# Experts' rows weighted on the way out and added by the scatter to an accumulator in memory; diagonal rows loaded with the pairs

## The chip, the cores and the metric

One core of a Trainium2 chip runs the whole program. Its engines work side by side, each through its own list of instructions: PE (TensorE, matrix products into PSUM), DVE (VectorE), ACT (ScalarE), POOL (GpSimd) and SP (SyncE, which here only issues DMAs). ACT and POOL issue DMAs too; all of them run on the same 16 DMA engines. The metric is the time of one execution on the chip in microseconds (us).

## The reference: what is computed

A decoder layer over 1024 tokens of width 1024: a mixer of two branches (a gated delta rule with 8 heads, worked in chunks, and a short gated convolution), its result added to x; then a mixture of 32 experts, of which each token has two; then a last RMSNorm.

```python
def reference(x, c, ...):
    ...
        x = x + gt1 * hybrid_mixer(h, ...)                 # this is x1 below
        h = rmsnorm(x, norm2_g[l]) * (1.0 + sc2) + sh2
        x = x + gt2 * hierarchical_moe(h, ...)
    return rmsnorm(x, normf_g)

def hierarchical_moe(h, ...):
    ...
    top_v, top_i = lax.top_k(e_logits, TOP_K)              # TOP_K = 2 experts of a token
    wts = p_group * jax.nn.softmax(top_v, axis=-1)
    ...
    def expert_block(args):
        xb, e = args
        hid = jax.nn.silu(xb @ w1[e]) * (xb @ w3[e])
        return hid @ w2[e]
    ys = lax.map(expert_block, (xs, block_expert)).reshape(cap, d)
    out = jax.ops.segment_sum(ys * buf_w[:, None], buf_tok, num_segments=m + 1)[:m]
```

## The kernel before

The kernel is written engine by engine, one list per engine, with semaphores between them; the order in a list is fixed by hand, so an instruction that waits holds up everything behind it on its engine. Products in float32 are made of three matmuls: each operand is split into a high part (ACT, a copy that rounds) and a low part (DVE, the operand less its high part).

Stages: the projections and the convolution branch; then, head by head, the delta rule; then the merge and the output projection, in which x1 is formed token tile by token tile (8 tiles of 128 tokens) and stays in SBUF; then the routing; then the experts; then the close.

**Heads.** For each head the inverse of a unit triangular 128x128 matrix per tile is built up from 16x16 diagonal blocks. The inverses of these go to memory (`inv_d`) and come back in three shapes: `pair_second` and `pair_first`, from which DVE makes the blocks beside the diagonal (`pair_inverse`), and `inv_rows`, from which POOL spreads the diagonal blocks into the matrix X by eight products with a mask (L784). SP issues the three loads in `inverse_rows`, the last of them after a wait for DVE's first product. When POOL and DVE are done, `cross_rows` sends the pairs' blocks out and back into X, and PE goes on with X.

**Experts.** Each expert has one block of up to 128 rows; blocks beyond that (`over_blocks`) are provided for and do not occur with these inputs. A block's weights come in six chunks of 1 MB (`load_chunk`, into six buffers `mw_raw`), are split by ACT (`split_hi`) and DVE (`split_lo`) into three buffers, and are used by PE: four chunks for the two products up, two for the product down. POOL gathers the rows of tokens three blocks ahead (`gather`, from `h2_d` into xg). In block b + 1 ACT copies the product of block b from PSUM to `y_sb` (`copy_y`, two buffers), and POOL scatters its rows to `y_d`, where each pair of token and expert has a row (2048 rows). The row numbers come from `ids`: `next_pairs` on DVE copies those of a block to `pair_now`.

**Close.** The weights of the pairs are made by DVE after the last block (`weights`). ACT turns each into a diagonal matrix (16 of them, `turn_w`). SP loads the two rows of each token, 1 MB per tile; PE adds them, weighted, into PSUM; DVE multiplies by `gt2_row` and adds x1; ACT takes the sum of squares and the root; DVE scales into `res`; ACT stores the tile. The trace names gt1_row and gt2_row both gt_row, and `h2_d` h_d.

Of the kernel before, what the change touches and what calls it, by code (L numbers as in the profile page):

```python
# [5 lines left out]
ALU = mybir.AluOpType  # L6
# [6 lines left out]
P = 128  # L13
# [32 lines left out]
def decoder_block(nc, x, c, w_ada, b_ada, norm1_g, w_in, conv_qkv_w, a_log, dt_bias, onorm_g, w_proj_a,  # L46
# [52 lines left out]
    y_d = nc.dram_tensor("y_d", [T * TOP_K, D], F32, kind="Internal").ap()  # L99
# [32 lines left out]
    wts = at("wts", [P, TOP_K, TT])  # L132
    tok_now = at("tok_now", [P, 2], I32)
    pair_now = at("pair_now", [P, 2], I32)
# [262 lines left out]
    y_t = at("y_t", [P, TT, TOP_K, D])  # L397
    assert top[0] <= R2
    top[0] = R2
    turn_w = at("turn_w", [P, TOP_K, TT, P])  # L400
    y_acc = at("y_acc", [P, 2, D])
    y_sq = at("y_sq", [P, D])
    res = at("res", [P, 2, D])
# [4 lines left out]
    with ctx:  # L408
# [114 lines left out]
        first_half_in = sem("first_half_in")  # L523
# [32 lines left out]
        w_turned = sem("w_turned")  # L556
        y_summed = sem("y_summed")
        acc_step = sem("acc_step")
# [4 lines left out]
        R_PREP, R_WEIGHTS, R_WTS = 1, 116, 143  # L563
# [161 lines left out]
        def _(pool):  # L725
# [81 lines left out]
            pool.wait_ge(out_mm, past(2 + 2 * TT))  # L807
            pool.memset(xg[:], 0.0).then_inc(pool_step, 1)
            pool.wait_ge(pool_step, 9 + len(LEVELS))
# [23 lines left out]
            with pool.Fori(0, NE // 2 - 2) as i:  # L833
                gather(2 * i + 3, 1)
                scatter(2 * i, 0)
                gather(2 * i + 4, 0)
                scatter(2 * i + 1, 1)
            gather(NE - 1, 1)
            for b in range(NE - 4, NE):
                scatter(b, b % 2)  # L840

            def over_pool(b, s, j):
                gather(b, s)
                scatter(b, s)
# [3 lines left out]
        def _(sp):  # L848
# [88 lines left out]
            def inverse_rows(h):  # L937
# [8 lines left out]
                sp.wait_ge(base_step, OPS * h + SUB_OPS + 1)  # L946
# [114 lines left out]

            sp.wait_ge(m_lo_done, 2 + KD)
            for n in range(2, TT):
# [3 lines left out]
                load_xr(n)  # L1067

            sp.wait_ge(out_mm, past(2 + 2 * TT))
            for off in range(4):  # L1070
                load_chunk(sp, 0, 0, off, off)

# [27 lines left out]
            for half in range(2):  # L1100
                cols = slice(half * HALF, (half + 1) * HALF)
                sp.dma_start(y_t[:, 0, :, cols], y_d[0:TOP_K * P, cols].rearrange("(p k) d -> p k d", k=TOP_K))\
                    .then_inc((first_half_in, tile_in[0])[half], 16)
            for n in range(1, TT):
# [6 lines left out]
            sp.dma_start(out[0, (TT - 1) * P:TT * P, HALF:], res[:, (TT - 1) % 2, HALF:]).then_inc(res_out[(TT - 1) % 2], 16)  # L1111
# [4 lines left out]
        def _(act):  # L1116
# [329 lines left out]
            def copy_y(s, before, used, bank=5):  # L1446
# [3 lines left out]
                act.activation(y_sb[:, s], ps[:, bank:bank + 2].rearrange("p a d -> p (a d)"), ACT.Copy)\  # L1450
                   .then_inc(y_copied, 1)
# [21 lines left out]
            block_act(0)  # L1473
            with act.Fori(0, NE // 2 - 1) as i:
# [19 lines left out]
            act.wait_ge(r_step, R_WTS)  # L1494
            for n in range(TT):
                for k in range(TOP_K):
                    act.activation(turn_w[:, k, n], ident[:], ACT.Copy, scale=wts[:, k, n:n + 1]).then_inc(w_turned, 1)

# [1402 lines left out]
```

## Time and profile before

| | |
|---|---|
| time, median of 3 runs | 2005.53 us (2003.84 to 2006.78) |
| the profiled execution, its own time | 2005.42 us |
| its span, first to last instruction | 2003.4 us |
| busy in the span: PE, DVE, ACT, POOL | 1940.9, 1346.3, 941.5, 207.4 us |
| mean granted clock of PE, as a share | 0.984 |
| read from HBM, written | 348.50 MB, 49.67 MB |

Busy time is a sum over stages with different limits: DVE is busy 67% of the span but far more of the experts' stage. Times in the trace are us from the start of the span. A row of the timeline gives an instruction's start, its length, and in brackets how long its engine was idle before it and what ended that. "To landing" is the time from a DMA's issue to its completion.

### The profile page before, as it was taken

The numbers are of one execution on the slowest core, as the hardware profiler recorded it, in microseconds if no ns is written. First come the engines' busy times: TensorE is split into PE (matmuls) and PEld (weight loads), VectorE is DVE, ScalarE is ACT, GpSimd is POOL, SyncE is SP. The second block draws the span as 40 slices with busy tenths as digits, with TensorE's granted clock in tenths as the row PEclk, the third lists the DMA queues.
The fourth block names the chain that finished last, engine by engine and source line by source line (L and its number), as shares of the span: only waits on it lengthen the run. The fifth ranks groups of instructions, "written<-read, shape, count | busy, mean of one in ns | idle before, by whom it ended". The sixth has DMA issues, their size and how long they took to land.

```text
span 2003.4 us, 28051 instructions
## 1 busy us (share of the span) xinstructions
PE 1940.9 (97%) x9687; PEld 1616.6 (81%) x9687; DVE 1346.3 (67%) x1786; ACT 941.5 (47%) x1279; POOL 207.4 (10%) x179
## 2 busy tenths in 40 slices
PE   6999999999999999999999999997999999999996
PEld 5788888888888888888888788886888888888882
DVE  6545454111758568577585545667999999999996
ACT  5211111111444525535345243214878887878863
POOL 0000000000110010010100000001222222222210
PEclk7999999999999999999999999997999999999998
DMA  8242423221323222232232659427999999999966
GB/s 315 68 125 74 147 73 106 76 64 62 101 76 81 72 70 80 67 98 67 63 83 72 208 192 307 145 101 294 374 378 381 382 378 387 380 389 384 397 257 255
DMA packets 220504, 382.11 MB, mean 191 GB/s; under 512 B 49909, under 2 KB 162982, under 8 KB 194982
## 3 DMA queue, kind: packets, MB, share of 16 engines
q1 hardware_dynamic: 202566, 333.89, 47.9%
q10 hardware_dynamic: 8672, 30.76, 4.0%
q0 software_dynamic: 9216, 16.80, 2.2%
q8 instruction: 31, 0.51, 0.1%
q14 instruction: 19, 0.16, 0.0%
HBM read 348.50 MB, written 49.67 MB: 199 GB/s over the span
## 4 chain that ended last, share of the span: by engine, by line
PE 61%; issue 25%; DMA 4%; DVE 4%; POOL 3%; ACT 2%; SPq 1%; ACTq 0%; POOLq 0%; DVEq 0%
PE ps L710 25%; PE ps L2775 17%; PE ps L2819 9%; PE ps L2670 4%; PE ps L2761 1%; POOL X L784 1%; POOL decay L777 1%; PE ps L2799 1%; DMA so_lo<-o_lo_d 1%; POOL decay L780 1%; PE ps L2692 1%; DMA ada_sh<-in_w_ada_dram 1%; DMA y_t<-y_d 0%; DMA out_dram<-res 0%; DMA xg<-h_d,tok_now 0%
## 5 line engine op out<-in xcount | busy, mean ns | idle before, releaser
L605 DVE TENSOR_TENSOR mw_lo<-mw_raw,mw_hi 128x2048 fp32r<-128x2048 f32 x192 | 436.8, 2289 | 43.2 <-ACT mw_hi L600 42.9
L710 PE MATMUL ps<-h_hi,w_lo 128*128 128x512 f32 x1152 | 462.0, 401 | 0.5 <-DVE h_lo L1572 0.5
L710 PE MATMUL ps<-h_hi,w_hi 128*128 128x512 f32 x1152 | 449.2, 390 | 0.0
L710 PE MATMUL ps<-h_lo,w_hi 128*128 128x512 f32 x1152 | 448.7, 389 | 0.0
L600 ACT ACTIVATE mw_hi<-mw_raw 128x2048 fp32r<-128x2048 f32 x192 | 368.1, 1919 | 115.3 <-PE ps L2775 66.0
L710 PEld LDWEIGHTS ps<-h_hi,w_hi 128*128 128x128 f32 x1152 | 216.2, 188 | 45.7
L710 PEld LDWEIGHTS ps<-h_hi,w_lo 128*128 128x128 f32 x1152 | 216.8, 188 | 41.0 <-DVE h_lo L1572 0.6
L710 PEld LDWEIGHTS ps<-h_lo,w_hi 128*128 128x128 f32 x1152 | 216.8, 188 | 39.3
L671 DVE TENSOR_TENSOR w_lo<-w_raw,w_hi 128x1024 fp32r<-128x1024 f32 x88 | 107.6, 1223 | 155.4 <-ACT w_hi L666 154.3
L2775 PE MATMUL ps<-mw_hi,xT_lo 128*128 128x512 f32 x512 | 203.5, 397 | 3.2 <-DVE xT_lo L2207 2.4
L2775 PE MATMUL ps<-mw_hi,xT_hi 128*128 128x512 f32 x512 | 200.7, 392 | 0.0
L2775 PE MATMUL ps<-mw_lo,xT_hi 128*128 128x512 f32 x512 | 199.9, 390 | 0.0
L666 ACT ACTIVATE w_hi<-w_raw 128x1024 fp32r<-128x1024 f32 x88 | 91.6, 1051 | 158.4 <-DVE sc_y L1672 76.3
L2775 PEld LDWEIGHTS ps<-mw_hi,xT_lo 128*128 128x128 f32 x512 | 96.5, 189 | 23.3 <-DVE xT_lo L2207 2.9
L2775 PEld LDWEIGHTS ps<-mw_hi,xT_hi 128*128 128x128 f32 x512 | 96.3, 188 | 20.9
L2775 PEld LDWEIGHTS ps<-mw_lo,xT_hi 128*128 128x128 f32 x512 | 96.7, 189 | 19.3
L819 POOL DMA_INDIRECT xg<-h_d,tok_now x32 | 81.2, 2536 | 291.8 <-DVE tok_now L2197 275.1
L2819 PE MATMUL ps<-mw_hi,hidT_lo 128*128 128x512 f32 x248 | 99.2, 400 | 0.0
L2819 PE MATMUL ps<-mw_lo,hidT_hi 128*128 128x512 f32 x248 | 96.7, 390 | 0.0
L2819 PE MATMUL ps<-mw_hi,hidT_hi 128*128 128x512 f32 x248 | 96.6, 390 | 0.0
L1919 DVE SCALAR_TENSOR_TENSOR S<-S,hgate,ps 128x128 f32<-128x128 f32 x48 | 16.7, 348 | 95.1 <-PE ps L2616 95.1
L1707 DVE SCALAR_TENSOR_TENSOR qk<-conv_in,hconv,qk 128x512 f32<-128x512 f32 x96 | 72.1, 751 | 2.9
(402 smaller groups left out, 3044.8 us busy)
## 6 DMA issues: line engine op xcount, KB each, us to landing
mw_raw<-in_w_dram SPq DMA_DIRECT2D x192, 1024.0 KB, 7.7
w_raw<-in_w_in_dram SPq DMA_DIRECT2D x72, 512.0 KB, 4.2
ada_b<-in_w_ada_dram SPq DMA_DIRECT2D x8, 2048.0 KB, 7.9
y_t<-y_d SPq DMA_DIRECT2D x7, 1024.0 KB, 10.5
ada_sc<-in_w_ada_dram SPq DMA_DIRECT2D x4, 1024.0 KB, 8.7
w_raw<-in_w_proj_b_dram SPq DMA_DIRECT2D x8, 512.0 KB, 4.2
merged_b_d<-sc_y ACTq DMA_DIRECT2D x8, 512.0 KB, 2.6
decay<-crow_d SPq DMA_DIRECT2D x8, 512.0 KB, 5.9
```

Of the source, the lines that this page charges most:

```text
L600: act.activation(mw_hi[off % NSPLIT][:], mw_raw[off % NRAW][:], ACT.Copy).then_inc(mw_hi_done, 1)
L605: dve.tensor_tensor(mw_lo[off % NSPLIT][:], mw_raw[off % NRAW][:], mw_hi[off % NSPLIT][:], ALU.subtract).then_inc(mw_lo_done, 1)
L666: act.activation(w_hi[:, t["slot"]], w_raw[:, t["slot"]], ACT.Copy).then_inc(w_hi_done, 1)
L671: dve.tensor_tensor(w_lo[:, t["slot"]], w_raw[:, t["slot"]], w_hi[:, t["slot"]], ALU.subtract).then_inc(w_lo_done, 1)
L710: last = pe.matmul(dst, lhs[:, s, k], rhs[:, k, cols], start=(k == 0 and part == 0), stop=(k == KD - 1 and part == 2))
L777: pool.tensor_tensor(decay[:], decay[:], neg_mask[:, None, :].to_broadcast([P, TT, P]), ALU.add)\
L780: pool.tensor_tensor(decay[:], decay[:], ncum[:, :, bass.ds(h, 1)].to_broadcast([P, TT, P]), ALU.add)\
L819: pool.indirect_dma_start(xg[:, s], None, h2_d, bass.IndirectOffsetOnAxis(tok_now[:, s:s + 1], axis=0), bounds_check=T - 1, oob_is_err=Fal ...
L1707: dve.scalar_tensor_tensor(out=dst[:, lo:hi], in0=src, scalar=w, in1=dst[:, lo:hi], op0=ALU.mult, op1=ALU.add).then_inc(steps, 1)
L2670: last = pe.matmul(ps[:, 2 * s + half], lhs, rhs[:, k, half * HALF:(half + 1) * HALF], start=(k == 0 and part == 0), stop=(k == KD - 1 and ...
L2775: last = pe.matmul(dst, lhs[:, k0 + k], rhs[:, cols], start=(first and k == 0 and part == 0), stop=(final and k == 3 and part == 2))
L2819: last = pe.matmul(ps[:, bank + half], lhs[:, 2 * part + f], rhs[:, cols], start=(part == 0 and f == 0 and n == 0), stop=(part == 1 and f ...
```

## The change

Two things are changed.

The load of `inv_rows` no longer waits for DVE's first pair product: SP issues it right behind `pair_first`. DVE's first pair product waits until it has landed as well.

The experts' rows are weighted before they leave, and the scatter adds them up. `acc_d`, one row per token, begins as x1, which SP stores tile by tile while x1 is being made. DVE makes the pairs' weights before block 0, ACT writes them to memory (`wts_d`) after block 0, and for each block POOL fetches the weights of its rows (`fetch_weights`, into `wt_now`). `copy_y` takes that column as its scale, POOL multiplies `y_sb` by `gt2_row`, waits for the scatter before, and scatters with an add to `acc_d`. At the close SP loads one row per token (512 KB per tile), ACT squares it, DVE scales it in place, and it is stored; PE has no part in the close.

```diff
-    y_d = nc.dram_tensor("y_d", [T * TOP_K, D], F32, kind="Internal").ap()
+    acc_d = nc.dram_tensor("acc_d", [T, D], F32, kind="Internal").ap()
+    wts_d = nc.dram_tensor("wts_d", [T * TOP_K, 1], F32, kind="Internal").ap()
...
-            def scatter(b, s):
+            def fetch_weights(b, s):
-                pool.wait_ge(y_copied, b + 1)
                 pool.wait_ge(pair_ready, b + 1)
                 pool.sem_inc(waits_passed, 1)
-                pool.indirect_dma_start(y_d, bass.IndirectOffsetOnAxis(pair_now[:, s:s + 1], axis=0), y_sb[:, s], None,
-                                        bounds_check=TOP_K * T - 1, oob_is_err=False).then_inc(y_out[s], 16)
+                pool.indirect_dma_start(wt_now[:, s:s + 1], None, wts_d, bass.IndirectOffsetOnAxis(slot_now[:, 0, s:s + 1], axis=0),
+                                        bounds_check=TOP_K * T - 1, oob_is_err=False).then_inc(wt_in[s], 16)
+
+            def scatter(b, s, before):
+                pool.wait_ge(y_copied, b + 1)
+                pool.tensor_tensor(y_sb[:, s], y_sb[:, s], gt2_row[:], ALU.mult).then_inc(y_weighted, 1)
+                wait_from(pool, y_out[1 - s], 16 * before)
+                pool.wait_ge(y_weighted, b + 1)
+                pool.sem_inc(waits_passed, 1)
+                pool.indirect_dma_start(acc_d, bass.IndirectOffsetOnAxis(slot_now[:, 1, s:s + 1], axis=0), y_sb[:, s], None,
+                                        bounds_check=T - 1, oob_is_err=False, compute_op=ALU.add).then_inc(y_out[s], 16)
...
             gather(2, 0)
-            with pool.Fori(0, NE // 2 - 2) as i:
+            pool.wait_ge(acc_in, 16 * (TT + 1))
+            pool.wait_ge(rows_in, 16 * 7)
+            def two_blocks(i):
+                fetch_weights(2 * i, 0)
                 gather(2 * i + 3, 1)
-                scatter(2 * i, 0)
+                scatter(2 * i, 0, i)
+                fetch_weights(2 * i + 1, 1)
                 gather(2 * i + 4, 0)
-                scatter(2 * i + 1, 1)
+                scatter(2 * i + 1, 1, i + 1)
...
-                sp.wait_ge(base_step, OPS * h + SUB_OPS + 1)
                 sp.dma_start(inv_rows[:], inv_d[0].rearrange("t p j -> p t j")).then_inc(base_moved, 16)
...
+            def store_x1(n):
+                sp.dma_start(acc_d[n * P:(n + 1) * P, :], x1[:, n]).then_inc(acc_in, 16)
...
-                sp.dma_start(y_t[:, n].rearrange("p k d -> p (k d)"),
-                             y_d[TOP_K * n * P:TOP_K * (n + 1) * P, :].rearrange("(p k) d -> p (k d)", k=TOP_K))\
-                    .then_inc(tile_in[n % 4], 16)
+                sp.dma_start(y_t[:, n], acc_d[n * P:(n + 1) * P, :]).then_inc(tile_in[n % 4], 16)
...
                 wait_from(act, y_out[s], 16 * before)
-                act.activation(y_sb[:, s], ps[:, bank:bank + 2].rearrange("p a d -> p (a d)"), ACT.Copy)\
-                   .then_inc(y_copied, 1)
+                act.wait_ge(wt_in[s], 16 * (before + 1))
+                act.activation(y_sb[:, s], ps[:, bank:bank + 2].rearrange("p a d -> p (a d)"), ACT.Copy,
+                               scale=wt_now[:, s:s + 1]).then_inc(y_copied, 1)
...
             block_act(0)
+            act.wait_ge(r_step, R_WTS)
+            act.dma_start(wts_d.rearrange("(n p k) o -> p n (k o)", p=P, k=TOP_K), wts[:]).then_inc(acc_in, 16)
...
-                dve.wait_ge(base_moved, moved(h, 144))
+                dve.wait_ge(base_moved, moved(h, 160))
...
             split_lo(dve, 0, 3)
+            weights()
             block_dve(0, 0, 0)
...
-                        dve.tensor_tensor(y_acc[:, s], ps[:, 2 * (n % 4):2 * (n % 4) + 2].rearrange("p b d -> p (b d)"),
-                                          gt2_row[:], ALU.mult).then_inc(acc_step, 1)
-                        dve.wait_ge(acc_step, 2 * n + 3)
-                        dve.tensor_tensor(y_acc[:, s], y_acc[:, s], x1[:, n], ALU.add).then_inc(acc_step, 1)
+                    dve.scalar_tensor_tensor(out=y_t[:, n, cols], in0=y_t[:, n, cols], scalar=stat3[:, 2, n:n + 1],
+                                             in1=nf_row[:, cols], op0=ALU.mult, op1=ALU.mult).then_inc(res_done, 1)
...
-                    for k in range(TOP_K):
-                        last = pe.matmul(ps[:, 2 * (n % 4) + half], turn_w[:, k, n], y_t[:, n, k, cols],
-                                         start=(k == 0), stop=(k == TOP_K - 1))
```

How this moves instructions shows at three places. The first is POOL's loop over blocks (two blocks a turn). Before, it alternates a gather and a scatter:

```order
L819 DMA xg<-h_d,tok_now 128x1024 [waits xT_mm]
L824 REGISTER_ALU
L827 DMA y_d<-y_sb,pair_now 2048x1024 [waits y_copied,pair_ready]
L815 REGISTER_ALU
L817 ISA [waits tok_ready]
```

Now a block has a fetch of weights, the gather, the product and the scatter, each behind the other:

```order
L825 DMA wt_now<-wts_d,slot_now 128x1 [waits pair_ready]
L814 REGISTER_ALU
L816 ISA [waits tok_ready]
L818 DMA xg<-h_d,tok_now 128x1024 [waits xT_mm]
L831 TENSOR_TENSOR y_sb<-y_sb,gt_row 128x1024 [waits y_copied]
L588 REGISTER_ALU
L835 DMA acc_d<-y_sb,slot_now 1024x1024 [waits y_out1,y_weighted]
```

The fetch for a block stands behind the scatter of the block before, and the product stands between ACT's copy of y and the scatter. The second place is SP's list for a head, where the three loads of the inverses stand, before:

```order
L942 DMA pair_second<-inv_d 128x1x64 [waits base_moved]
L944 DMA pair_first<-inv_d 128x1x256
L947 DMA inv_rows<-inv_d 128x8x16 [waits base_step]
L953 DMA cross_d<-pair_cross 128x64 [waits decay_log,base_step]
L957 DMA X<-cross_d 16x8x16 [waits base_moved]
```

and now:

```order
L960 DMA pair_second<-inv_d 128x1x64 [waits base_moved]
L962 DMA pair_first<-inv_d 128x1x256
L964 DMA inv_rows<-inv_d 128x8x16
L970 DMA cross_d<-pair_cross 128x64 [waits decay_log,base_step]
L974 DMA X<-cross_d 16x8x16 [waits base_moved]
```

The order is the same, and inv_rows has lost its wait for DVE (`base_step`). The third place is ACT's list at the close, before (the diagonal matrices, then square, root and store):

```order
L1497 ACTIVATE turn_w<-ident,wts 128x128 x15
L1505 ACTIVATE y_sq,stat_242<-y_acc 128x1024 [waits acc_step]
L1508 ACT_TABLE_LOAD
L1508 ACTIVATE stat_242<-stat_242,eps_col 128x1 [waits x1_squared]
L1505 ACTIVATE y_sq,stat_242<-y_acc 128x1024 [waits acc_step]
```

and now:

```order
L1469 ACTIVATE y_sb<-ps,wt_now 128x1024 [waits wt_in1,y_out1,mw_used]
L1521 ACTIVATE y_sq,stat_240<-y_t 128x1024 [waits tile_in0]
L1524 ACT_TABLE_LOAD
L1524 ACTIVATE stat_240<-stat_240,eps_col 128x1 [waits x1_squared]
L1521 ACTIVATE y_sq,stat_240<-y_t 128x1024 [waits tile_in1]
```

ACT's square waits for the load of a tile (`tile_in`), no longer for DVE's sum (`acc_step`), and the copy of y, at the top, waits for the weights of its rows (`wt_in`).

## Rows read from the trace of the kernel before

**Rows 1.** Windows: busy us (instructions) per engine, PE's clock, DMA share, GB/s

```profile
1500.00:1600.00 100.00, 100.00 (x474) 83.14 (x473) 92.92 (x68) 80.80 (x63) 22.60 (x12) 1.00 0.99 381
```

**Rows 2.** Timeline of one block of experts, DVE, then ACT

```profile
1518.89 4.48 DVE L605 TENSOR_TENSOR mw_lo<-mw_raw,mw_hi 128x2048 fp32r<-128x2048 f32 x2
...
1523.62 2.29 DVE L605 TENSOR_TENSOR mw_lo<-mw_raw,mw_hi 128x2048 fp32r<-128x2048 f32 x1 [0.18 <-ACT mw_hi L600]
...
1520.77 1.01 ACT L1450 ACTIVATE y_sb<-ps 128x1024 f32<-128x1024 f32 x1
```

**Rows 3.** Lines with ns min/median/max, and timeline pieces, POOL beside DVE

```profile
L777 POOL TENSOR_TENSOR decay<-decay,neg_mask x8: 2372/2387/2407, 505.5 to 1058.7; 128x1024 f32<-128x1024 f32 x8
...
L1704 DVE TENSOR_SCALAR qk<-conv_in,hconv x32: 484/487/1261, 509.0 to 1102.7; 128x512 f32<-128x512 f32 x32
...
508.05 1.92 POOL L780 TENSOR_TENSOR decay<-decay,ncum 128x1024 f32<-128x1024 f32 x1 [0.18 <-POOL decay L777]
...
509.00 1.26 DVE L1704 TENSOR_SCALAR qk<-conv_in,hconv 128x512 f32<-128x512 f32 x1 [4.20 <-ACT conv_in L1235]
...
L784 POOL TENSOR_TENSOR X<-inv_rows,sub_mask x64: 452/462/1237, 547.9 to 1116.0; 128x128 f32<-128x128 f32 x64
...
546.74 1.93 DVE L1782 TENSOR_TENSOR pair_prod<-pair_half,pair_first 128x1024 f32<-128x1024 f32 x1
...
547.93 4.19 POOL L784 TENSOR_TENSOR X<-inv_rows,sub_mask 128x128 f32<-128x128 f32 x8 [37.96 <-DMA inv_rows<-inv_d]
```

**Rows 4.** PE's waits from 500 to 1130: us in total, times, longest

```profile
PE ps L2529 <- DMA X<-cross_d: 7.6, 7, 1.6
```

**Rows 5.** Timeline of one head, from the loads of the inverses on

```profile
622.06 0.60 SPq L944 DMA_DIRECT2D pair_first<-inv_d  x1
...
625.20 1.22 DVE L1779 TENSOR_TENSOR pair_prod<-pair_second,pair_raw 128x1024 f32<-128x1024 f32 x1
...
626.45 0.38 SPq L947 DMA_DIRECT2D inv_rows<-inv_d  x1
...
628.89 4.21 POOL L784 TENSOR_TENSOR X<-inv_rows,sub_mask 128x128 f32<-128x128 f32 x8 [49.20 <-DMA inv_rows<-inv_d]
...
633.29 0.35 SPq L953 DMA_DIRECT2D cross_d<-pair_cross  x1
```

**Rows 6.** Timeline of ACT, last split of block 0 and first copy of y

```profile
1403.66 1.92 ACT L600 ACTIVATE mw_hi<-mw_raw 128x2048 fp32r<-128x2048 f32 x1 [0.32 <-PE ps L2775]
...
1414.49 1.00 ACT L1450 ACTIVATE y_sb<-ps 128x1024 f32<-128x1024 f32 x1
```

**Rows 7.** The chain that ended last, at the close: start, us, what

```profile
1949.35 1.03 ACT y_sb L1450
1951.26 4.50 DMA y_d<-y_sb,pair_now
...
1973.69 8.20 DMA out_dram<-res
```

**Rows 8.** The tile y_d: landing of the 32 scatters

```profile
DMA to landing us min/median/max: 3.3/9.4/12.5
```

**Rows 9.** Timeline of the close: POOL, ACT (ACTq its issues), DVE

```profile
1945.82 0.97 POOL L827 DMA_INDIRECT y_d<-y_sb,pair_now  x1 [14.10 <-ACT y_sb L1450]
...
1968.14 1.28 ACT L1508 ACT_TABLE_LOAD   x1
...
1976.21 1.06 ACT L1505 ACTIVATE y_sq<-y_acc 128x1024 f32<-128x1024 f32 x1 [2.44 <-DVE y_acc L2298]
...
1977.61 0.34 ACTq L1501 DMA_DIRECT2D out_dram<-res  x1
...
1999.27 1.42 DVE L2307 SCALAR_TENSOR_TENSOR res<-y_acc,stat,nf_row 128x512 f32<-128x512 f32 x2
```

**Rows 10.** DMA issues of the page: KB each, median us to landing

```profile
mw_raw<-in_w_dram SPq DMA_DIRECT2D x192, 1024.0 KB, 7.7
w_raw<-in_w_in_dram SPq DMA_DIRECT2D x72, 512.0 KB, 4.2
```

More of the change, by code:

```diff
@@ L131, in decoder_block @@
     G_LOG, G_BETA, G_NBETA, G_KBG, G_KDEC, G_LAST = range(6)
-    wts = at("wts", [P, TOP_K, TT])
+    wts = at("wts", [P, TT, TOP_K])
     tok_now = at("tok_now", [P, 2], I32)
-    pair_now = at("pair_now", [P, 2], I32)
+    slot_now = at("slot_now", [P, 2, 2], I32)
+    wt_now = at("wt_now", [P, 2])
     OVER_STEP = 4
@@ L396, in decoder_block @@
     top[0] = R1
-    y_t = at("y_t", [P, TT, TOP_K, D])
+    y_t = at("y_t", [P, TT, D])
     assert top[0] <= R2
     top[0] = R2
-    turn_w = at("turn_w", [P, TOP_K, TT, P])
-    y_acc = at("y_acc", [P, 2, D])
     y_sq = at("y_sq", [P, D])
-    res = at("res", [P, 2, D])
     stat3 = at("stat3", [P, 3, TT])
@@ L554, in decoder_block @@
         y_out = [sem(f"y_out{n}") for n in range(2)]
-        w_turned = sem("w_turned")
-        y_summed = sem("y_summed")
-        acc_step = sem("acc_step")
+        y_weighted = sem("y_weighted")
+        wt_in = [sem(f"wt_in{n}") for n in range(2)]
         res_done = sem("res_done")
         res_out = [sem(f"res_out{n}") for n in range(2)]
-        R_PREP, R_WEIGHTS, R_WTS = 1, 116, 143
+        R_PREP, R_WEIGHTS, R_WTS = 1, 116, 139
         read_step, both_step, rank_step, pos_step, at_step = {}, {}, {}, {}, {}
@@ L807, in _ @@
             pool.wait_ge(out_mm, past(2 + 2 * TT))
+            pool.memset(wt_now[:], 0.0).then_inc(pool_step, 1)
             pool.memset(xg[:], 0.0).then_inc(pool_step, 1)
-            pool.wait_ge(pool_step, 9 + len(LEVELS))
+            pool.wait_ge(pool_step, 10 + len(LEVELS))
             for n in range(2):
@@ L1071, in _ @@
                 load_chunk(sp, 0, 0, off, off)
+            for n in range(TT - 2, TT):
+                sp.wait_ge(x1_done, past(2 + 2 * n + 2))
+                store_x1(n)
             def load_block(b, e_next):
@@ L1099, in _ @@
             sp.wait_ge(xT_mm, 2 * NE + 2 * OVER_STEP * rounds)
[L1100 to L1104, printed above, removed]
+            for n in range(TT):
                 if n >= 4:
                     sp.wait_ge(tile_in[n % 4], tile_arrivals(n - 4))
-                sp.dma_start(y_t[:, n].rearrange("p k d -> p (k d)"),
-                             y_d[TOP_K * n * P:TOP_K * (n + 1) * P, :].rearrange("(p k) d -> p (k d)", k=TOP_K))\
-                    .then_inc(tile_in[n % 4], 16)
+                sp.dma_start(y_t[:, n], acc_d[n * P:(n + 1) * P, :]).then_inc(tile_in[n % 4], 16)
             sp.wait_ge(res_done, TT + 1)
-            sp.dma_start(out[0, (TT - 1) * P:TT * P, HALF:], res[:, (TT - 1) % 2, HALF:]).then_inc(res_out[(TT - 1) % 2], 16)
+            sp.dma_start(out[0, (TT - 1) * P:TT * P, HALF:], y_t[:, TT - 1, HALF:]).then_inc(res_out[(TT - 1) % 2], 16)
             for s in range(2):
@@ L1492, in _ @@
             over_blocks(act, over_act)
-            act.wait_ge(r_step, R_WTS)
-            for n in range(TT):
-                for k in range(TOP_K):
-                    act.activation(turn_w[:, k, n], ident[:], ACT.Copy, scale=wts[:, k, n:n + 1]).then_inc(w_turned, 1)
             def store(n, cols):
                 act.wait_ge(res_done, n + 1)
-                act.dma_start(out[0, n * P:(n + 1) * P, cols], res[:, n % 2, cols]).then_inc(res_out[n % 2], 16)
+                act.dma_start(out[0, n * P:(n + 1) * P, cols], y_t[:, n, cols]).then_inc(res_out[n % 2], 16)
             for n in range(TT):
-                act.wait_ge(acc_step, 2 * n + 4)
-                act.activation(y_sq[:], y_acc[:, n % 2], ACT.Square, accum_out=stat3[:, 0, n:n + 1])\
+                act.wait_ge(tile_in[n % 4], tile_arrivals(n))
+                act.activation(y_sq[:], y_t[:, n], ACT.Square, accum_out=stat3[:, 0, n:n + 1])\
                    .then_inc(x1_squared, 1)
@@ L2261, in _ @@
             over_picks()
-            weights()
             over_table(src)
@@ new lines, in _ @@
+            for n in range(TT):
+                dve.wait_ge(x1_root, TT + n + 1)
+                dve.reciprocal(stat3[:, 2, n:n + 1], stat3[:, 1, n:n + 1]).then_inc(x1_inv, 1)
+                dve.wait_ge(x1_inv, TT + n + 1)
+                for cols in (slice(0, D),) if n < TT - 1 else (slice(0, HALF), slice(HALF, D)):
+                    dve.scalar_tensor_tensor(out=y_t[:, n, cols], in0=y_t[:, n, cols], scalar=stat3[:, 2, n:n + 1],
+                                             in1=nf_row[:, cols], op0=ALU.mult, op1=ALU.mult).then_inc(res_done, 1)
```

63 lines of the change are left out of this document (13 added, 50 removed).

## The prediction

> **What bounds the kernel now.** I read the windows first, then the timeline of one block of the experts' stage, then the waits of PE in the heads' stage, and last the chain that ended last, for the close of the program. In the experts' stage PE is busy all of a hundred us, DVE 92.9 of them, ACT 80.8, and the DMA engines 0.99 at 381 GB/s [rows 1]. The reader should see there that PE is the bound but that DVE has only some 7 us in 100 left, so whatever takes more than that from DVE becomes the pace. One block is 17.71 us: the copy of y stands at 1414.49 and, six blocks on, at 1520.77 [rows 2, 6]. DVE's free time in it is 17.71 x 0.071 = 1.25 us, so its own work is 16.46 us. In the heads' stage PE waits for one thing only, the blocks of X that come back from memory: 7.6 us in seven waits [rows 4]. At the end, the last scatter lands at 1951.26 + 4.50 = 1955.8, and 47.6 us of reading, summing and normalizing follow up to 2003.4 [rows 7].
>
> The sum is made against the profiled execution, 2005.4 us with a span of 2003.4; the median of the runs, 2005.5, is the same within 0.1. A difference under 0.2%, 4 us, I count as no change.
>
> **Term 1, the diagonal rows: -4 us (0 to -7.6).** Now the load of inv_rows is issued at 626.45, after DVE's first pair product, and POOL spreads the rows from 628.89 to 633.10; the pairs go out to memory at 633.29 because of POOL [rows 5]. After, the load follows pair_first's at about 622.7 and, at the 2.4 us it takes now (626.45 to 628.89), lands at 625.1. DVE's wait moves to that load, but DVE starts the product at 625.20 today, so the new wait hides. POOL can finish some 3 us earlier, but its eight products now meet DVE's two, 1.22 and 1.93 us, which also read two tiles of SBUF, and hold each other (term 3). I take 1.5 to 2 us of lead for the X blocks, enough for PE's wait of 1.1 us, and give back half, because DVE, which has no gap in this stretch, is late by up to 0.9 us for the next product. Whole gain 7.6, none 0.
>
> **Term 2, the first weights: +8.5 us once (0 to +19).** ACT writes the weights to memory after block 0, when its last split ends at 1403.66 + 1.92 = 1405.6, and POOL fetches row weights only when that has landed. ACT wants the first ones at 1414.49 [rows 6]. The write has 1024 runs of 8 bytes, 64 per DMA engine, and stands beside full weight loads. A store on that queue took 8.20 us beside loads [rows 7]; a scatter lands after 9.4 in the middle and 3.3 at best [rows 8]. 8.2 + 9.4 from 1405.6 is 1423.2, 8.7 late. Best: 3.3 twice, 1412.2, nothing late. Worst: each run waits its turn behind a weight packet; the store had eight 4 KB runs per engine, and 64 would cost many times its 8.20, until the weight loads run dry. The last of them is issued about 3 us after ACT stops and lands 7.7 later [rows 10]: 1425, some 3 for the rest of the write, 3.3 for the fetch, so 17 to 19 late.
> The Trainium skill (DMA: Bandwidth & Descriptors, Queues, rings and completion order) has each DMA engine change rings only after a whole packet of several descriptors. By that rule 64 small runs are a few turns, and the write costs what the store did: the middle value; no run here shows which.
>
> **Term 3, the product on POOL: +25.5 us (0 to +33).** This is the largest. POOL now multiplies y_sb by gt2_row, 128x1024 with two SBUF inputs; the nearest row, decay plus neg_mask of that size, takes 2.39 us [rows 3]. It starts when the copy of y ends, 1520.77 + 1.00 = 1521.8. DVE is then inside the split that runs to 1523.4, and starts the next at 1523.62 [rows 2]; both read mw_raw and mw_hi. What POOL and DVE do to each other is in [rows 3]. DVE's tensor_scalar at 509.00 ran 1261 ns against 487 in the middle, and ended 0.29 us after POOL's product, which ran from 508.05 to 509.97. The other way round, POOL's first spread at 547.93 began while DVE's product of two SBUF tiles ran to 548.67; the longest spread is 1237 ns against 462, and 547.93 + 1.237 is 0.50 after DVE's end. So one waits for the other's whole instruction. POOL's product therefore starts at 1523.4 and ends at 1525.8, and the split due at 1523.62 waits. DVE's work per block becomes 16.46 + 2.39 = 18.85 us at most. The tensor_scalar had 0.20 us of its 0.49 behind it when POOL ended, and the copy of the indices (0.15) can pass under POOL: 18.5 at least. Both exceed 17.71, so DVE becomes the pace: +0.8 to +1.1 us, I take 0.85, for each of the 30 blocks whose y is copied inside the loop. The row in which POOL came first is of an instruction with one input; read narrowly it leaves the splits free, and the term is 0, the low end.
> The Trainium skill (SBUF — State Buffer, Who interferes with whom) says that a VectorE instruction with two SBUF inputs and a GpSimd one that reads SBUF exclude each other fully, and one with a PSUM input does not take part. By it xT_lo, hid and hidT_lo could run under the product; none of them is DVE's next instruction there, so it too gives 0.8 to 1.1 a block.
>
> **Term 4, the hand-over at the end: +7.5 us (+5 to +11).** Today scatter 30 is issued at 1945.82 [rows 9] and the last copy runs 1949.35 to 1950.4 [rows 7]. After, scatter 30 follows the wait for DVE's last split (about 1 us) and the product: 1949.2, plus 0.97. Only then does POOL issue the fetch for block 31, which lands 3.3 to 4.5 later, about 1954. The copy waits for it: 1955.1. Product 2.39 and the 0.9 between a copy's end and the issue today: 1958.4; landing 4.5: 1962.9 to 1963.3, against 1955.8. Accumulating reads the row first; that is why the range goes to +11.
>
> **Term 5, the end without sums: -24 us (-20 to -26).** PE's 64 matmuls with their y_t rows of 1 MB, two DVE products and sums per tile, and ACT's sixteen turns go. What remains: 0.2 to the first load, 4.2 for 512 KB [rows 10], then ACT's square, root and store issue, 1977.95 - 1976.21 = 1.74 per tile [rows 9], eight times 13.9, one table load 1.28, the last scale 1.42 + 0.2 and, as today from 2000.7 to 2003.4, 2.7 for the last store: 23.9 against 47.6. DVE's share per tile, about 1.5, hides under ACT's.
>
> **At nothing.** Six of the x1 stores (512 KB each) lie under PE's output projection; the last two stand on SP between the first weight loads, which are there well before the first gather lands; without that cover they cost 1 MB at 381 GB/s, 2.8 us. The weights' four small DVE operations, under 1 us, fall where DVE waits for ACT's splits at the start of block 0. The accumulate's extra read, at most what the scatter moves today, is hidden behind the landing time that the loads have spare; rival B is what it costs if not.
>
> Sum: -4 + 8.5 + 25.5 + 7.5 - 24 = +13.5, 2019 us. With term 3 at 24 to 33 and the others at their bounds, 2001 to 2048.
>
> **The rivals.** *A, DVE is not held* (faster). If the splits run on at 2.29 us while POOL multiplies, term 3 is 0 and the sum is -12: 1993 us. It decides when less than 1.25 us of the product falls on DVE, its free time; up to 0.4 us a block over that it is still no loss. For it speaks that no row has a split beside a POOL product. Against: both rows of term 3.
> *B, POOL's chain or the queue becomes the pace* (much slower). From the copy's end POOL waits 1.6 us for the split, multiplies 2.39, issues 0.9 later; the accumulate lands after 9.4 to 12.5 [rows 8], and the next fetch stands behind it on the same queue; the copy takes 1.0. That is 15.3 to 18.4 us, so the fetch ends with DVE or before. If the accumulate and fetch together take 14 us, the chain is 19.9 instead of 17.7, and 30 blocks cost 66: 2060 us. It decides from about 12.7 us of landing. The trace has no accumulate.
> *C, about half of the hold is absorbed* in DVE's gaps: 0.4 a block, 12.5 in all, and the time stays within 4 us of today: 2006.
>
> **How the numbers follow.** Forecast 0.60 (its own range 2006 to 2038, since its terms will not all lie at one end), A 0.17, B 0.12, C 0.11. The time is the forecast's, 2019. The range goes from 1995, which leaves out the larger part of A, to 2044, which leaves out most of B: about 0.2 together. Faster than 2001.4: A and a little of the forecast's low end, 0.19. Within 4 us: most of C, 0.08. Slower: the rest, 0.73.
>
> **What would show it.** Term 3: a split (mw_lo, 2.29 us today) of about 4.4 us, or started late by POOL, once a block, blocks of 18.5 us, and PE waiting for mw_lo. Term 1: no wait of PE for X in the heads. Term 2: one wait of ACT for wt_now in block 1. Term 5: about 24 us from the last landing to the end. The forecast is wrong if blocks stay at 17.7, or if ACT waits for wt_now in every block.

## The result, and the profile after

The changed kernel took 2032.2 us (2028.57 to 2033.04, 4 runs) against 2004.74 for the kernel before on the same chip: a ratio of 1.0127 (1.0111 to 1.0143). The forecast, 2019 us and slower, had the sign and about half of the size. The profiled execution has a span of 2031.3 us, 27.9 more than before.

The windows of the experts' stage come first (columns as in [rows 1]):

```profile
1500.00:1600.00 100.00, 97.31 (x456) 78.97 (x456) 97.77 (x66) 77.52 (x61) 53.62 (x23) 1.00 0.99 363
1600.00:1700.00 100.00, 98.21 (x458) 80.05 (x457) 99.98 (x68) 78.14 (x62) 53.06 (x22) 1.00 1.00 370
1800.00:1900.00 100.00, 95.73 (x450) 78.00 (x449) 97.92 (x65) 76.51 (x60) 52.10 (x22) 1.00 0.98 363
```

PE was full before [rows 1]. Now DVE is full at 99.98 from 1600 to 1700, and from 1800 on neither PE nor DVE is: there a third thing sets the pace. (From 1500 to 1600 DVE is short of full because ACT waited 1.79 us for one block's row weights.) One block, by the timelines of ACT, POOL and DVE:

```profile
1532.78 1.10 ACT L1469 ACTIVATE y_sb<-ps,wt_now 128x1024 f32<-128x1024 f32 x1
...
1551.15 1.09 ACT L1469 ACTIVATE y_sb<-ps,wt_now 128x1024 f32<-128x1024 f32 x1
...
1533.96 3.69 POOL L831 TENSOR_TENSOR y_sb<-y_sb,gt_row 128x1024 f32<-128x1024 f32 x1 [4.22 <-ACT y_sb L1469]
...
1530.91 4.48 DVE L603 TENSOR_TENSOR mw_lo<-mw_raw,mw_hi 128x2048 fp32r<-128x2048 f32 x2
1535.31 2.37 DVE L2217 COPY slot_now<-ids 128x2 int32 x1
1537.59 4.48 DVE L603 TENSOR_TENSOR mw_lo<-mw_raw,mw_hi 128x2048 fp32r<-128x2048 f32 x2
```

A block is 18.37 us, from copy to copy. POOL's product starts at 1533.96 and lasts 3.69 us, where it takes 2.35 undisturbed: it waits until DVE's split ends at 1535.39. DVE's next instruction, a copy of two integers per partition, then lasts 2.37 us, until the product has ended at 1537.65; in block 1, with no product beside it, the same copy took 0.17. Here are that block's row and the rows of ACT and POOL around the first weights:

```profile
1415.35 0.17 DVE L2217 COPY slot_now<-ids 128x2 int32 x1
...
1402.02 0.38 ACTq L1494 DMA_DIRECT2D wts_d<-wts  x1
...
1414.06 2.25 POOL L825 DMA_INDIRECT wt_now<-wts_d,slot_now  x1 [25.06 <-DMA wts_d<-wts]
...
1421.40 1.11 ACT L1469 ACTIVATE y_sb<-ps,wt_now 128x1024 f32<-128x1024 f32 x1 [8.48 <-DMA wt_now<-wts_d,slot_now]
```

The write of the weights was issued at 1402.0, POOL's first fetch waited for its landing until 1414.06, and ACT waited 8.48 us for the fetch. Next, ACT's waits from 1376 to 1700 and then from 1700 to 1960 (us in total, times, longest), and lines of the page on queues and DMA issues:

```profile
ACT mw_hi L598 <- DMA mw_raw<-in_w_dram: 1.4, 2, 1.2
...
ACT mw_hi L598 <- DMA mw_raw<-in_w_dram: 36.0, 28, 2.3
ACT y_sb L1469 <- DMA wt_now<-wts_d,slot_now: 4.4, 1, 4.4
```

```profile
q0 software_dynamic: 10240, 16.82, 3.4%
...
mw_raw<-in_w_dram SPq DMA_DIRECT2D x192, 1024.0 KB, 11.8
...
acc_d<-y_sb,slot_now POOLq DMA_INDIRECT x32, 11.6
```

ACT waited for no weight load in this stage before. Now it does, almost only in the second half, and a load lands after 11.8 us where [rows 10] has 7.7. POOL's queue (q0), 2.2% of the 16 engines' span before, takes 3.4%, and a scatter lands after 11.6 us where [rows 8] has 9.4. At the heads and at the end (PE's wait for X from 500 to 1130; the last copy of y in ACT's timeline; the last scatter and the first load in the chain that ended last):

```profile
PE ps L2520 <- DMA X<-cross_d: 0.3, 1, 0.3
```

```profile
1995.71 1.11 ACT L1469 ACTIVATE y_sb<-ps,wt_now 128x1024 f32<-128x1024 f32 x1 [11.42 <-DMA wt_now<-wts_d,slot_now]
```

```profile
2000.12 6.35 DMA acc_d<-y_sb,slot_now
...
2006.63 3.82 DMA y_t<-acc_d
```

The wait for X is gone [rows 4]; the last scatter lands at 2006.5, and 24.8 us follow, where 47.6 followed before [rows 7].

### The profile page after: what moved, and what is told of

It is laid out like the page before. It is cut to its first block and busy times, and to the rows that moved or that the text cites. A ratio compares the mean times of both kernels' runs of the same rounds, so it can differ in the third digit from the quotient of the medians.

```text
span 2031.3 us, 28014 instructions
## 1 busy us (share of the span) xinstructions
PE 1927.1 (95%) x9613; PEld 1606.6 (79%) x9613; DVE 1382.1 (68%) x1768; ACT 939.6 (46%) x1263; POOL 402.4 (20%) x244
## 5 line engine op out<-in xcount | busy, mean ns | idle before, releaser
L2766 PE MATMUL ps<-mw_hi,xT_lo 128*128 128x512 f32 x512 | 208.9, 408 | 30.6 <-DVE mw_lo L603 28.6
L831 POOL TENSOR_TENSOR y_sb<-y_sb,gt_row 128x1024 f32<-128x1024 f32 x32 | 109.5, 3423 | 163.2 <-ACT y_sb L1469 163.2
L782 POOL TENSOR_TENSOR X<-inv_rows,sub_mask 128x128 f32<-128x128 f32 x64 | 49.2, 804 | 354.0 <-DMA inv_rows<-inv_d 354.0
## 6 DMA issues: line engine op xcount, KB each, us to landing
mw_raw<-in_w_dram SPq DMA_DIRECT2D x192, 1024.0 KB, 11.8
```

The source lines that it names most:

```text
L782: last_spread = pool.tensor_tensor(X[:, t].rearrange("p (m r) -> p m r", r=SUB), inv_rows[:, t, None, :].to_broadcast([P, NSUB, SUB]), sub ...
L831: pool.tensor_tensor(y_sb[:, s], y_sb[:, s], gt2_row[:], ALU.mult).then_inc(y_weighted, 1)
L2766: last = pe.matmul(dst, lhs[:, k0 + k], rhs[:, cols], start=(first and k == 0 and part == 0), stop=(final and k == 3 and part == 2))
```

## The experiments

Two theories. H: the loss in the blocks is POOL's product holding DVE, as the prediction had it. Q: beside that, the scatter that adds loads the DMA engines so much that the weight loads are a second pace, hidden at first by their lead. Each kernel ran beside runs of the kernel before on the same chip.

| kernel | median us | before, there | ratio (interval) |
|---|---|---|---|
| e1 no product | 2022.74 | 2005.57 | 1.0093 (1.0077 to 1.0108) |
| e2 scatter writes | 2025.34 | 2005.57 | 1.0107 (1.0091 to 1.0122) |
| e3 neither | 1997.99 | 2005.57 | 0.9962 (0.9953 to 0.9972) |
| e4 rows only | 2000.95 | 2005.57 | 0.9976 (0.9967 to 0.9986) |
| e5 sooner | 2022.53 | 2005.69 | 1.0073 (1.0052 to 1.0093) |
| e6 factors by DVE, sum complete | 2017.49 | 2005.69 | 1.0062 (1.0041 to 1.0082) |
| e7 product beside PSUM reads | 2004.83 | 2005.69 | 0.9992 (0.9979 to 1.0005) |
| e8 pairs, gt2 in the rows | 1997.43 | 2005.69 | 0.9957 (0.9941 to 0.9973) |
| e9 half of the adds | 1996.26 | 2007.15 | 0.9949 (0.9933 to 0.9964) |
| e10 e8 with eight buffers | 1996.35 | 2007.15 | 0.9952 (0.9940 to 0.9964) |
| e11 weights first | 2018.76 | 2005.94 | 1.0060 (1.0041 to 1.0079) |
| e12 e6 with weights first | 2016.10 | 2005.94 | 1.0046 (1.0029 to 1.0063) |

**e1, the changed kernel without POOL's product.**

```diff
                 pool.wait_ge(y_copied, b + 1)
-                pool.tensor_tensor(y_sb[:, s], y_sb[:, s], gt2_row[:], ALU.mult).then_inc(y_weighted, 1)
...
-                pool.wait_ge(y_weighted, b + 1)
```

> The changed kernel without POOL's product of y_sb and gt2_row, so its rows go out without the factor gt2. Theory H (the loss is DVE's hold by the product): the blocks fall from 18.37 us and more to 17.7, the hand-over at the end loses 2.4, and the time is 1994 to 2002. Theory Q (the accumulating scatter needs so much of the DMA engines that the weights' loads are a second pace of about 18.85 us a block, hidden until their lead is used up near block 16): the blocks begin at 17.7, ACT waits for mw_raw from about the seventh block on, the later blocks stay at 18.8 to 18.9, and the time falls by only 3 to 10 us, to 2022 to 2029.

Measured 2022.74, inside Q's range. The first blocks are 17.7 us, but from the eighth interval on they are mostly 18.3 to 19.8, 19.0 in the mean. ACT's wait from 1376 to 1960 and a window:

```profile
ACT mw_hi L598 <- DMA mw_raw<-in_w_dram: 98.7, 102, 2.7
```

```profile
1800.00:1900.00 100.00, 94.41 (x434) 75.22 (x433) 84.33 (x62) 74.81 (x59) 28.35 (x16) 1.00 0.98 361
```

DVE is at 84 and PE at 94 of 100: both wait for weights that ACT has not got. Taking the product away only let the other pace come out.

**e2, a scatter that writes, and e3, neither product nor add.**

```diff
                 pool.indirect_dma_start(acc_d, ..., y_sb[:, s], None,
-                                        bounds_check=T - 1, oob_is_err=False, compute_op=ALU.add).then_inc(y_out[s], 16)
+                                        bounds_check=T - 1, oob_is_err=False).then_inc(y_out[s], 16)
```

> The changed kernel with the scatter writing its rows in place of adding them, so acc_d keeps one row per token and not the sum. H alone (adding costs nothing): 2029 to 2034, as the changed kernel. Q: ACT no longer waits for mw_raw, all blocks stand at 18.37 us, DVE's pace under the hold, and the time is 2014 to 2022.

> The changed kernel without POOL's product and with a scatter that writes in place of adding, so both the factor gt2 and the sum over a token's rows are left out. H and Q both: blocks of 17.7 us as before, and 1992 to 1999, below the kernel before, because the rows and the close still gain. If the blocks stay over 18 us a third thing holds them (the fetch of the weights, or ACT's copy with a scale), and the time is over 2005.

e2 took 2025.34, some 3 us over the expected range; its profiled execution, with 2021.14 the shortest of four that went up to 2028.66, is inside it, and what the others spent more is not shown. ACT never waits for a weight load in its blocks, and almost every one is 18.36 to 18.40 us with DVE full; below are a window of e2 and the line of the page on its queue. e3 took 1997.99, as expected, with PE full at 17.71 us a block; its window is the third fence.

```profile
1700.00:1800.00 100.00, 97.85 (x459) 79.45 (x458) 99.98 (x66) 77.42 (x61) 56.99 (x23) 1.00 0.97 366
```

```profile
q0 software_dynamic: 10240, 16.82, 2.2%
```

```profile
1700.00:1800.00 100.00, 100.00 (x474) 83.12 (x473) 93.02 (x69) 81.20 (x62) 37.49 (x18) 1.00 0.99 384
```

So by the medians the product by itself costs 27 us (2025.34 - 1997.99), and the add by itself 25 (2022.74 - 1997.99). Together they cost 34 (2032.2 - 1997.99), and not 52: one lies largely under the other. The spans of the profiled executions give 23, 21 and 35. The fetch of weights and ACT's copy with a scale, which e3 keeps, leave the block at 17.71.

**e4, the kernel before with the diagonal rows' load alone.**

```diff
-                sp.wait_ge(base_step, OPS * h + SUB_OPS + 1)
                 sp.dma_start(inv_rows[:], ...)
...
-                dve.wait_ge(base_moved, moved(h, 144))
+                dve.wait_ge(base_moved, moved(h, 160))
```

> The kernel before with the load of the diagonal rows put with the pairs and nothing else. The step of the prediction as the changed kernel's trace shows it: PE's waits for X in the heads go from 7.6 us to under 1 and the program is 4 to 5.5 us shorter, 1999 to 2001. Rival: the lead is given back where POOL's spreads and DVE's products meet, and the time is within 2 us of before.

Measured 4.6 us faster (2005.57 - 2000.95). PE's waits for X in the heads:

```profile
PE ps L2528 <- DMA X<-cross_d: 0.3, 1, 0.3
```

**e5, the weights sooner, and e11, the same with the x1 stores left in place.** e11 is e5 without its first two pieces.

```diff
-            for n in range(TT - 2, TT):
-                sp.wait_ge(x1_done, past(2 + 2 * n + 2))
-                store_x1(n)
...
             load_block(0, 1)
+            for n in range(TT - 2, TT):
+                ...
...
-            block_act(0)
             act.wait_ge(r_step, R_WTS)
             act.dma_start(wts_d.rearrange("(n p k) o -> p n (k o)", p=P, k=TOP_K), wts[:]).then_inc(acc_in, 16)
+            block_act(0)
...
                 pool.tensor_tensor(y_sb[:, s], y_sb[:, s], gt2_row[:], ALU.mult).then_inc(y_weighted, 1)
+                if ahead:
+                    fetch_weights(b + 1, 1 - s)
```

> The changed kernel with its weights sooner: wts_d is written before block 0's work on ACT, each block's fetch is issued ahead of the scatter before it (so the fetches of blocks 28 and 31 too), and the last two x1 stores stand behind the first ten weight loads. The waits these take away are 8.5 us in block 1, about 4.4 in block 28, about 4 at the hand-over to block 31 and 2.5 at the first gather, 19 in all. If each lies on the path: 2012 to 2016. If the loads of the weights are the pace anyway (Q) and only used the stalls to catch up: 5 to 10 us are won, 2022 to 2027.

> As e5, but the last two x1 stores stay ahead of the second batch of weight loads, as in the changed kernel: in e5 they landed 24 us after their issue and held the first fetch for 23 us. ACT's wait in block 1 (8.5 us in the changed kernel, 5.75 in e5) goes to 0 to 1. If that wait lies on the path: the first copy of y stands near 1413 and the whole is 8 to 14 us below the changed kernel, 2018 to 2024, some 3 below e5. If the loads take it back: 2023 to 2028, within 2 us of e5.

e5 took 2022.53, inside Q's range, but it spoiled itself as a test: the moved x1 stores stood behind ten weight loads, and the first fetch, which waits for them too, came only 3 us sooner (1411.0, in the changed kernel 1414.06). By the tile wt_now, what POOL waited for:

```profile
DMA acc_d<-x: 23.1, 1
```

In e11 ACT doesn't wait for weights in block 1, the first copy of y stands at 1415.50 (1421.40 in the changed kernel), and the time is 2018.76, inside its range and 13 us below the changed kernel by the medians. The stalls for weights were on the path. But the later blocks are mostly still 18.9 to 19.1, and ACT waits longer for weight loads than in the changed kernel, where it waits 37.2 us; that a stall had given the loads time to catch up would explain it:

```profile
ACT mw_hi L598 <- DMA mw_raw<-in_w_dram: 58.2, 52, 1.8
```

**e6 and e12, both factors applied by DVE from PSUM.** e6 is e5 with this, e12 is e11 with this; the sum over a token's rows is complete.

```diff
+            def weigh_y(s, before, used, bank=5):
+                ...
+                dve.scalar_tensor_tensor(out=y_sb[:, s], in0=ps[:, bank:bank + 2].rearrange("p a d -> p (a d)"),
+                                         scalar=wt_now[:, s:s + 1], in1=gt2_row[:], op0=ALU.mult,
+                                         op1=ALU.mult).then_inc(y_copied, 1)
...
                 next_pairs(b, s, half)
+                weigh_y(1 - s, half if s else half - 1, PER * b + 4)
```

> As e5, and the factors wt and gt2 are both applied by one scalar_tensor_tensor of DVE that reads y from PSUM, in place of ACT's copy and POOL's product; the sum is complete. DVE's own work per block would be about 16.2 + 1.25 = 17.4 us. Q: the blocks begin at 17.7 to 17.9, the adding scatter then makes the loads the pace at 18.9 to 19.3 a block from about the eighth on, and the time is the 2022.7 of the kernel without the product less the stalls, 2005 to 2012, no gain over before. H alone: 17.7 to 17.9 throughout, 1985 to 1992.

> The kernel with both factors applied by DVE from PSUM, with the x1 stores where the changed kernel has them; the sum is complete. It has no product of POOL and no late weights left, so it shows what adding in memory costs by itself: blocks of 17.7 us that pass to 18.7 to 19.2 once the loads' lead is used up, and 2013 to 2019, still above the kernel before by 0.4 to 0.7 per cent. If the late weights were what used up the lead: blocks under 18.2 and below 2005.

e6 took 2017.49, above the 2005 to 2012 I expected by Q: I had taken the stalls off in full, though the loads seem to use them to catch up. e12 hit its range at 2016.10. Its blocks are 17.7 for the first five intervals and then mostly 18.4 to 19.3. The first row is e12's wait of ACT from 1376 to 1975, then a window, then the landing of the weight loads:

```profile
ACT mw_hi L598 <- DMA mw_raw<-in_w_dram: 127.1, 114, 2.1
```

```profile
1700.00:1800.00 100.00, 97.83 (x452) 78.26 (x451) 93.08 (x71) 71.36 (x55) 31.55 (x16) 1.00 1.00 359
```

```profile
mw_raw<-in_w_dram SPq DMA_DIRECT2D x192, 1024.0 KB, 14.1
```

With nothing held on DVE and no late weights, adding in memory still ends 0.46% above the kernel before. From 1440 to 1940 POOL waits for the landing of the scatter before in none of the changed kernel, e1 and e12: the loads themselves come late, landing after 14.1 us in e12.

**e7, POOL's product where DVE reads PSUM.** It starts from e3 and has this ahead of each gather:

```diff
+            def beside(b):
+                pool.wait_ge(xT_hi_done, 2 * b + 5)
+                pool.tensor_tensor(nf_row[:], nf_row[:], gt2_row[:], ALU.mult).then_inc(y_weighted, 1)
+                pool.wait_ge(y_weighted, b + 1)
```

> The kernel without product and without adding (its factor gt2 and the sum left out), plus one product of POOL per block of the same size and form on rows that the blocks don't use (nf_row by gt2_row, so the last factor is wrong too), started where DVE's next instructions read PSUM (xT_lo and hid, 2.3 us together). If POOL's product holds only DVE instructions that read nothing but SBUF: blocks of 17.7 us, 1996 to 2001. If it holds any DVE instruction: xT_lo or hid of over 2.5 us once a block, blocks of about 18.3 us and 2015 to 2026, as with the product beside the splits.

The timelines of DVE and POOL:

```profile
1612.48 2.29 DVE L603 TENSOR_TENSOR mw_lo<-mw_raw,mw_hi 128x2048 fp32r<-128x2048 f32 x1 [0.36 <-ACT mw_hi L598]
1614.69 1.28 DVE L2229 TENSOR_TENSOR xT_lo<-ps,xT_hi 128x512 fp32r<-128x512 f32 x2
1615.88 1.10 DVE L2237 TENSOR_TENSOR hid<-ps,gate_act 128x512 f32<-128x512 f32 x1
1616.82 4.58 DVE L603 TENSOR_TENSOR mw_lo<-mw_raw,mw_hi 128x2048 fp32r<-128x2048 f32 x2
...
1613.02 4.03 POOL L844 TENSOR_TENSOR nf_row<-nf_row,gt_row 128x1024 f32<-128x1024 f32 x1 [5.93 <-ACT xT_hi L1457]
```

POOL's product waits for the split that runs to 1614.77 and ends at 1617.05. In that time xT_lo and hid take their usual 1.28 and 1.10 us; only the pair of splits behind them is 0.1 longer. So operations that read PSUM were not held. DVE's idle time from 1440 to 1900 is the same in e7 and in e3 (33.2 us before its splits), and PE waits for no split there. The blocks are still 17.89 us in the mean and the time 2004.83, some 4 us over the range expected. The gather, which now stands behind the product on POOL, accounts for it as far as the trace goes. From 1440 to 1900 PE waits for xg in five blocks, 1.7 us in all, and its loading of stationary operands (PEld) stands idle at the line that reads xg, where e3 has neither:

```profile
PEld ps L2758 <- issue: 6.6, 13, 0.9
```

The profile names no releaser for these 6.6 us, so that they too are the gather is likely and not shown. One gather is issued at 1564.42 in e7 and its rows are used from 1574.80 on, 10.4 us later; in e3 15.0 us lie between (1557.65 to 1572.63).

**e8, the pairs kernel with gt2 in the rows, and e10, with eight buffers of res.** e8 is e4 with gt2 applied as y leaves PSUM and taken out of the close.

```diff
+                dve.tensor_tensor(y_sb[:, s], ps[:, bank:bank + 2].rearrange("p a d -> p (a d)"), gt2_row[:],
+                                  ALU.mult).then_inc(y_copied, 1)
...
-                                          gt2_row[:], ALU.mult).then_inc(acc_step, 1)
-                        dve.wait_ge(acc_step, 2 * n + 3)
-                        dve.tensor_tensor(y_acc[:, s], y_acc[:, s], x1[:, n], ALU.add).then_inc(acc_step, 1)
+                                          x1[:, n], ALU.add).then_inc(acc_step, 2)
```

> The kernel before with the diagonal rows' load, and with gt2 applied to each y row by DVE from PSUM in place of ACT's copy; nothing is added in memory, and the close keeps its sums by PE but DVE has one operation less per tile (3.7 to 2.5 us). If DVE's 16.2 + 1.2 = 17.4 us fit under PE's 17.71: blocks stay at 17.7, the close falls from 47.6 to 38 to 41, and the time is 1991 to 1996. If the product makes a split late on DVE: PE waits for mw_lo each block, 17.9 or more, and the gain of the close is given back, 1998 to 2006.

```diff
-    res = at("res", [P, 2, D])
+    res = at("res", [P, TT, D])
...
-                    if m >= 2:
-                        dve.wait_ge(res_out[m % 2], 16 * (m // 2))
```

> The pairs kernel with gt2 in the rows, with eight buffers of res in place of two, so DVE's last scale waits for no store. In its profile DVE waited 3.2 us for a store of 8.6 us once in the close and had 2.7 us per tile after it. If that wait is on the path: 2 to 3.5 us less, 1993.5 to 1996 against 1997.4. If PE's sums or the loads set the close: within 1 us of 1997.4.

e8 took 1997.43, 8.3 us below the kernel before there, a little above its range. A window of e8:

```profile
1700.00:1800.00 100.00, 100.00 (x476) 83.23 (x475) 97.79 (x75) 76.13 (x58) 32.29 (x12) 1.00 1.00 385
```

DVE is at 98, PE still at 100, the block at 17.71: the product of 1.22 us fits. e10 took 1996.35, 1.1 us less where 2 to 3.5 were expected if the wait lay on the path, and its ratio of 0.9952 against 0.9957 is no difference. The wait for a store was under PE's sums, which now set the close (the chain of e10):

```profile
1963.05 24.29 PE ps L2860 x56
```

Both are faster than the kernel before and the changed one.

**e9, half of the adds.** It starts from e6.

```diff
-                                        bounds_check=T - 1, oob_is_err=False, compute_op=ALU.add).then_inc(y_out[s], 16)
+                                        bounds_check=T - 1, oob_is_err=False,
+                                        **(dict(compute_op=ALU.add) if s == 0 else {})).then_inc(y_out[s], 16)
```

> The kernel with the product by DVE from PSUM, but only the even blocks' scatters add their rows; the odd ones write them, so the sum is not complete. With all blocks adding the blocks stood at about 19.0 us and with none at 17.7, PE's pace. Q, a load on the DMA engines in proportion to the rows added: the mean block falls to 18.1 to 18.5, and the time is 1997 to 2006 against 2017.5. If the loss is one of order or of a threshold (a wait that any adding scatter brings): blocks of 18.8 or more stay, and 2012 or more.

Measured 1996.26, just under Q's range. The blocks stay at 17.7 for eleven intervals and are 18.46 in the mean from the fifteenth to the twenty-ninth (0.75 over PE's pace, where e12 has 1.2 to 1.3). POOL's queue and ACT's wait:

```profile
q0 software_dynamic: 10240, 16.82, 2.8%
```

```profile
ACT mw_hi L598 <- DMA mw_raw<-in_w_dram: 75.6, 70, 2.2
```

2.2, 2.8 and 3.4% for no, half and all adds: the load on the DMA engines grows with the rows added, and no threshold shows in it. The time does not grow in step (21 us lie between half and all); that the loads' lead hides the first part would account for it.

## Why the prediction was right or wrong, step by step

The 27.9 us of the two spans, by the prediction's steps:

| step | forecast | measured |
|---|---|---|
| heads | -4 | -4.9 |
| last x1 stores ("at nothing") | 0 | +3.3 |
| first weights | +8.5 | +8.5 |
| hold by the product | +25.5 | +19.8 |
| the add's read ("at nothing"), with what is left over | 0 | +8.2 |
| fetch of block 28 (not foreseen) | - | +4.4 |
| hand-over at the end | +7.5 | +11.4 |
| close | -24 | -22.8 |

How each is read: the heads by the last products of the routing, at 1366.84 before and 1361.92 after. The x1 stores by block 0's last split, only 1.66 us earlier than in [rows 6], so 3.3 are lost between; 2.5 of them are the first gather's landing (1374.15 - 1363.49 = 10.7, before 8.1), which the prediction priced at 2.8 without cover. Where the two stores are moved behind the loads (e5, e6, e9), the third gather is issued 21.2 to 21.8 us after the first, against 24.5 in the changed kernel and 20.5 before. The hold is 30 blocks of 18.37 - 17.71. From the first copy to the last there are 39.45 us more than before; less the hold, less the 7.1 by which the last interval grew (12.54 against 5.44), 12.5 are left: 4.4 for the weights of block 28 and 8.2 otherwise. The same sum for e2, which doesn't add, leaves 1.6, so some 6.5 of the 8.2 are the add's; they fall where ACT waits for loads. The hand-over is those 7.1 and 4.3 more from the last copy to the landing (10.8 against 6.4).

**The hold** is the mechanism that the prediction named, and e2 against e3 shows it alone. Two things in it were off. The instruction held is the copy of the indices, which the prediction let pass under POOL, and not the split. And DVE's own work is 18.37 - 2.2 = 16.2 us, not 16.46, since instructions that follow each other at once overlap by 0.1 (two splits 4.48, one 2.29); hence 0.66 a block and not 0.85. Rival A is out by e2 against e3, and the 0.4 a block of C is too little. The Trainium skill (SBUF — State Buffer, Who interferes with whom) lists a VectorE copy, in its two-port modes, among the operations that contend with GpSimd, and a lock that holds for a whole instruction; the 2.37 us agree with both, and e7's 1.28 and 1.10 us with its exemption of instructions that have at most one input in SBUF, outside those modes.

**The add's read is the step that failed.** The prediction said that it "is hidden behind the landing time that the loads have spare". Landing time was spare, but it does not follow that the DMA engines were, at 0.99 busy before [rows 1]. Each block's loads fell a little further behind, the six buffers hid it for some fifteen blocks, and then ACT waited. As an estimate, the loads' own pace is e12's 18.97 us a block: behind blocks of 18.37 they lose 0.6 a block and last fifteen blocks, behind e12's 17.71 they lose 1.26 and last five, which is one lead of 6 to 9 us.

Rival B had the queue as a pace, but by the landing of one scatter, over 12.7 us; the scatters landed after 11.6 in the median and 12.4 at most, just below that, and the pace came from the weight loads in another queue. That the scatter's landing was no pace in the changed kernel shows in its blocks of 18.37 and in POOL, which never waited for one. Beside blocks 1, 28 and 31 ACT waited for a fetch of row weights twice, 2.0 us together.

In the changed kernel the add costs only some 7 us (2032.2 - 2025.34) because DVE's hold slows the blocks to 18.37; without the hold it costs 25 (e1 against e3). The range held the result partly by luck: the hold came out 5.7 us smaller than forecast and hid most of the add, so that a forecast with the add priced by itself and the hold added to it would have been too high. The Trainium skill (Collectives: The Full Stack, The bandwidth ceiling: the fold count and why AG ≠ RS ≠ AR) says of a ReduceScatter that its add needs two source reads on the same ring and that it so runs at half the rate of an AllGather, which copies. A scatter is another case, but the 2.2, 2.8 and 3.4% agree: gathers and scatters move the same 2048 rows, so an estimate gives the plain scatters half of the 2.2%, and adding takes these 1.1 to 2.3%, about twice.

**First weights, heads and close** came within 2 us of the forecast. For the first weights that is luck in part: the write was issued as block 0's last split began and not when it ended, and landed after 11.2 us and not 8.2, and the fetch took 7.3 (1414.06 to 1421.40) and not 9.4; the three offset each other. That the stalls for weights cost what they last is shown in part: e11 took most of three of them away and won 13 us. **The hand-over** was too small by 4: the last add landed after 6.35 us against 4.50 [rows 7], and the last fetch kept ACT waiting 11.42. It was not foreseen that the fetch of block 28 stands behind the last gather in POOL's list, which waits for the token numbers of block 31.

What stays open: why the later blocks of e1 (18.3 to 19.8) scatter more widely than those of e12, and how much room the DMA engines had before; e3's 17.71 with 0.99 busy only says that it was enough.

## What to carry to other kernels

Adding in memory doesn't save the read of a close, it moves it to every scatter; so ask first how busy the DMA engines are in the stage that takes it, and don't take spare landing time for spare capacity. Two paces that lie under each other cost less than their sum (34 us here, and not 27 + 25), so each has to be measured with the other taken away. A product of two SBUF tiles on POOL belongs beside DVE instructions that read PSUM (e7, where no such instruction was held, though the gathers came late), or, better, into the DVE instruction that empties PSUM, as in e8: 1.22 us of DVE per block, nothing on PE, and 8 us won, of which e4 has 4.6 with the rows' load alone.

## What the runs showed of the hardware that I had not expected

A copy of two integers per partition on DVE lasted 2.37 us, not 0.17, because POOL's product had the turn: the instruction held can be a very small one. In the heads POOL's eight spreads and DVE's pair products now meet, as term 1 had it, and eight spreads take 6.17 us instead of 4.21 [rows 5]; PE's wait for X goes all the same. Two scatters that add to one tensor, one behind the other, land after 6.2 us each at the end of e11, when the last weight chunk has been split; the last plain one took 4.50 [rows 7], 3.97 in e2 and 4.78 in e3.
